# Modulation tiles read earlier by VectorE, with gate1's sum, gate tiles and broadcasts moved up, in a decoder layer on eight cores

## What was changed

VectorE reads modulation tiles up to 28 before it takes the kv latent's sum (26 before), up to 34 before the query latent's norm (28), up to 36 between the two softmaxes (29), up to 38 after the second (31), and the last two after attention. So that group 6 may start, gate1's group is added over the partitions in the second projection, copied to `gg2` by ScalarE, and put into its bank again by a product with the identity after attention. Output tiles no longer wait for modulation tiles. In the routing, gate2's tiles are each used one place earlier. In the experts' part TensorE makes the first half of a unit (broadcast, or the dots of a shared expert) two units ahead, where it was the broadcast one unit ahead.

```diff
@@ -50,12 +50,12 @@
 WT = KD // 2
 G_GATE1, G_SHIFT2, G_SCALE2 = QUARTERS, QUARTERS + 1, QUARTERS + 2
 ADA_TILES = QUARTERS * QT + 3 * WT
-ADA_AT = (26, 28, 29, 31)
-OUT_AFTER = {4: 33, 5: 35, 6: 36, 7: 37}
+ADA_AT = (28, 34, 36, 38)
 G2_RING = 1
 MULTI = 5
 MULTI_AT = (0, 1, 8, 15, 22)
 OUTSIDE = float(2 ** 20)
+AHEAD = 2
 F32 = mybir.dt.float32
 BF16 = mybir.dt.bfloat16
@@ -290,7 +290,7 @@
         v_full = [sem(f"v_full{q}") for q in range(ROWS)]
         w_used, ada_used, ones_ok, c_exp, c_ok = map(sem, ("w_used", "ada_used", "ones_ok", "c_exp", "c_ok"))
         x_sq, x_mm, x_aff, x_root, xr_ok, h_ok = map(sem, ("x_sq", "x_mm", "x_aff", "x_root", "xr_ok", "h_ok"))
-        mod_mm, mod_ok = sem("mod_mm"), sem("mod_ok")
+        mod_mm, mod_ok, gate1_ev, gate1_mm = map(sem, ("mod_mm", "mod_ok", "gate1_ev", "gate1_mm"))
         p1_ev, kv_sq, kv_mm, kv_aff, kv_root, kv_ok = map(sem, ("p1_ev", "kv_sq", "kv_mm", "kv_aff", "kv_root", "kv_ok"))
         q_sq, q_ev, q_mm, q_aff, q_root, q_ok, mv_ev = map(sem, ("q_sq", "q_ev", "q_mm", "q_aff", "q_root", "q_ok", "mv_ev"))
         mq_mm, mq_ev, ql_mm, ql_ev = map(sem, ("mq_mm", "mq_ev", "ql_mm", "ql_ev"))
@@ -347,9 +347,6 @@
             for m, (name, i, width) in enumerate(TILES):
                 if m >= WRING:
                     sp.wait_ge(w_used, m - WRING + 1)
-                if name == "out" and i in OUT_AFTER:
-
-                    sp.wait_ge(ada_used, ada_done(OUT_AFTER[i]))
                 i += G2_RING if name == "gate2" else 0
                 sp.dma_start(w_tile(m)[:, 0:width], args[f"w_{name}"][i]).then_inc(w_full[m % WRING], 16)
             for b in range(2):
@@ -477,6 +474,14 @@
                     for b in range(KKV):
                         last = mm(ps[:, 7, T:2 * T], ones[:, :], kvsq[:, b, :], start=b == 0, stop=b == KKV - 1)
                     last.then_inc(kv_mm, 1)
+                if k == KD // 2 + 2:
+
+                    pe.wait_ge(p1_ev, 7)
+                    pe.wait_ge(ada_used, KD * (G_GATE1 + 1))
+                    for j in range(HS):
+                        last = mm(ps[block_rows(j), 6, :], ones[:, 0:OWN], acc[:, G_GATE1 % 2, j * CB:(j + 1) * CB],
+                                  start=True, stop=True)
+                    last.then_inc(mod_mm, 1)
             def token_sum(col, n, parts, ready, done):
@@ -505,6 +510,7 @@
             last.then_inc(kt_mm, 1)
             pe.wait_ge(mq_ev, 1)
+            pe.wait_ge(gate1_ev, 1)
             for g in range(2):
                 for j in range(HS):
                     last = mm(ps[block_rows(j), 6, g * T:(g + 1) * T], qT[:, g, j, :], mkT[:, g * HS + j, :],
@@ -634,7 +640,11 @@
                 repeated(bank, r, start=False).then_inc(mod_mm, 1)
             pe.wait_ge(ld_wide, 16)
-            mod_wide(G_GATE1, 0, R_GATE1)
+            repeated(0, R_GATE1, stop=False)
+            pe.wait_ge(gate1_ev, 1)
+            for j in range(HS):
+                last = mm(ps[block_rows(j), 0, :], ident[:, j * OWN:(j + 1) * OWN], gg2[:, :], start=False, stop=True)
+            last.then_inc(gate1_mm, 1)
             pe.wait_ge(o_ok, 1)
             own_product("out", 4, lambda k: oT[:, k, :])
             for bank, r in ((5, R_OM), (6, R_PF), (3, R_OF)):
@@ -680,7 +690,7 @@
             pe.wait_ge(csb_ok, 1)
             repeated(7, R_GATE2, stop=False)
-            gate2(0, 3)
+            gate2(0, 4)
             pe.wait_ge(tabs_ok, 1)
@@ -694,7 +704,7 @@
                 if t % 4 == 3:
                     last.then_inc(oht_mm, 1)
             both.then_inc(cnt_mm, 1)
-            gate2(3, 4)
+            gate2(4, 5)
             pe.wait_ge(slots_ok, 1)
             for g in range(OWN // 4):
@@ -704,14 +714,14 @@
                 for t in range(4 * g, 4 * g + 4):
                     last = mm(ps[:, 4 + g % 3, (t % 4) * NK:(t % 4 + 1) * NK], oh1T[:, t, :], slots[:, :], start=True, stop=True)
                 last.then_inc(look_mm, 1)
-            gate2(4, 6)
+            gate2(5, 7)
             pe.wait_ge(gw_ok, 1)
             for t in range(OWN):
                 c0 = (t % 16) * 3 * MULTI
                 last = mm(ps[:, 2 + t // 16, c0:c0 + 3 * MULTI], oh1[:, t, :], gw[:, t, :], start=True, stop=True)
             last.then_inc(gam_mm, 1)
-            gate2(6, KD // 2)
+            gate2(7, KD // 2)
             def broadcast(t):
@@ -749,13 +759,21 @@
             pe.wait_ge(idx_ok, 1)
             pe.wait_ge(gam_ok, 1)
             pe.wait_ge(g2_ok, 1)
+
+            def first_half(n):
+
+                kind, i = UNITS[n]
+                if kind == "own":
+                    broadcast(i)
+                else:
+                    shared_dots(n, i)
+                    shared_sum(i)
+
+            for n in range(AHEAD):
+                first_half(n)
             for n, (kind, i) in enumerate(UNITS):
-                if kind == "multi":
-                    shared_dots(n, i)
-                if n + 1 < len(UNITS) and UNITS[n + 1][0] == "own":
-                    broadcast(UNITS[n + 1][1])
-                if kind == "multi":
-                    shared_sum(i)
+                if n + AHEAD < len(UNITS):
+                    first_half(n + AHEAD)
                 pe.wait_ge(v_full[n % ROWS], 16 * (n // ROWS + 1))
                 if kind == "own":
                     pe.wait_ge(mix_ok, i + 1)
@@ -808,6 +826,8 @@
                 fn(flat(mkT[:, 2 * b:2 * b + 2, :]), ps[:, 3 + b, :], ACT.Copy).then_inc(p1_ev, 1)
             act.wait_ge(p1_ev, 2)
             fn(flat(kvsq[:, :, :]), flat(kvT[:, :, :]), ACT.Square).then_inc(kv_sq, 1)
+            act.wait_ge(mod_mm, G_GATE1 + 1)
+            fn(gg2[:, :], ps[:, 6, :], ACT.Copy).then_inc(gate1_ev, 1)
             act.wait_ge(kv_aff, 1)
             fn(rkv, rkv, ACT.Sqrt).then_inc(kv_root, 1)
@@ -1067,7 +1087,7 @@
             ada(ADA_AT[3], ADA_TILES)
-            dve.wait_ge(mod_mm, 1 + G_GATE1)
+            dve.wait_ge(gate1_mm, 1)
             dve.wait_ge(wide_ev, 1)
             link(tt(om[:, :], ps[:, 0, :], om[:, :], ALU.mult))
             tt(t1[:, :], ps[:, 4, :], om[:, :], ALU.mult)
```

## The program it belongs to

```python
cs = silu(c)
mod = (cs @ w_ada + b_ada).reshape(B, 6, 1, 2048)      # 100 MB of weights for one row
shift1, scale1, gate1, shift2, scale2, gate2 = ...
h = rmsnorm(x, g_pre_mix) * (1 + scale1) + shift1
q_lat, kv_lat, k_rope, mq, mk, mv = split(h @ w_in)
o_mla = mla_group(q_lat, kv_lat, k_rope, ...)          # latent attention, 8 heads
o_moba = moba_group(mq, mk, mv)                        # 8 heads with a distance penalty
o = concat([rmsnorm(o_mla), rmsnorm(o_moba)])
x = x + gate1 * rmsnorm(o @ w_out, g_post_mix)
h2 = rmsnorm(x, g_pre_ffn) * (1 + scale2) + shift2
y2 = peer(h2, ...)      # top 16 of 128 x 128 experts per head; rows of u and v gathered by index
x = x + gate2 * rmsnorm(y2, g_post_ffn)
```

## The kernel as it stood

| | |
|---|---|
| time, median of 3 runs | 747.09 us (746.58 to 747.45) |
| the profiled execution's time | 747.23 us |
| its span, the slowest of 8 cores (core 2) | 745.4 us |
| spans of the cores | 737.7 to 745.4 us |
| PE, DVE, ACT, POOL busy | 67%, 46%, 13%, 13% |
| bytes moved by DMA, mean rate | 243.10 MB, 326 GB/s |
| chain that ended last | DMA 49%, PE 22%, DVE 18% |

### One profiled run, no edit

One profiled execution on the slowest core, in us unless ns is written; L12 is line 12 of the kernel. 1 busy time (PEld: TensorE's weight loads), 2 busy tenths in 40 slices (PEclk: granted clock), 3 DMA queues, 4 the chain that ended last, 5 costly groups with the idle time before them and its releaser, 6 DMA issues.

```text
span 745.4 us, 5928 instructions; the slowest of 8 cores (737.7 to 745.4 us)
## 1 busy us (share of the span) xinstructions
PE 496.6 (67%) x2342; PEld 218.6 (29%) x2342; DVE 344.5 (46%) x560; ACT 96.5 (13%) x227; POOL 95.8 (13%) x119
## 2 busy tenths in 40 slices
PE   0429369969987676787762136847473769868676
PEld 0327247757522222232510001101121413213111
DVE  0855557455544333004677353202990164474544
ACT  2100010100200000023110001101110322322112
POOL 1000000000000000000000000000016253554500
PEclk9859859998876686778866555567566676777655
DMA  8999999999999999987999999999989999999993
GB/s 275 338 345 335 346 340 333 345 339 345 344 341 345 339 335 340 337 288 233 324 339 341 343 348 346 313 344 341 349 300 306 342 343 331 325 346 339 322 339 120
DMA packets 25673, 243.10 MB, mean 326 GB/s; under 512 B 5373, under 2 KB 6141, under 8 KB 6269
## 3 DMA queue, kind: packets, MB, share of 16 engines
q0 software_dynamic: 16560, 145.06, 57.0%
q1 hardware_dynamic: 8496, 97.22, 38.7%
q10 hardware_dynamic: 590, 0.45, 0.2%
HBM read 260.59 MB, written 0.26 MB: 350 GB/s over the span
## 4 chain that ended last, share of the span: by engine, by line
DMA 49%; PE 22%; DVE 18%; issue 4%; ACT 4%; another core or an unknown queue 3%; DVEq 0%; ACTq 0%; POOL 0%; POOLq 0%; SPq 0%
DMA ring<-w_ada 23%; DMA wring<-w_p 12%; DMA wring<-w_pq 7%; DVE u_rows L1215 6%; PE ps L465 5%; DVE acc L954 4%; DMA v_rows<-v_experts,idx_v 4%; DMA wring<-w_out 3%; PE ps L452 2%; PE ps L766 2%; PE ps L734 2%; PE ps L447 1%; PE ps L617 1%; PE ps L723 1%
## 5 line engine op out<-in xcount | busy, mean ns | idle before, releaser
L954 DVE SCALAR_TENSOR_TENSOR acc<-ring,small,acc 128x1024 f32<-128x1024 f32 (+1 forms) x105 | 182.7, 1740 | 106.0 <-DMA ring<-w_ada 103.0
L465 PE MATMUL ps<-wring,hT 128*128 128x512 f32 x128 | 81.2, 793 | 30.2 <-DMA wring<-w_p 29.4
L1215 DVE SCALAR_TENSOR_TENSOR u_rows<-u_rows,ps 128x1024 f32<-128x1024 f32 x64 | 75.5, 1218 | 36.0 <-PE ps L723 24.2
L367 POOL DMA_DIRECT2D ring<-w_ada x40 | 21.8, 547 | 390.3 <-DVE acc L954 389.5
L766 PE MATMUL ps<-v_rows,mixw 128*32 128x512 f32 x256 | 48.9, 846 | 25.3 <-ACT mixw L908 12.6
L452 PE MATMUL ps<-hT,wring 128*128 128x256 f32 x256 | 62.3, 399 | 0.0
L617 PE MATMUL ps<-wring,oT 128*32 128x512 f32 x128 | 25.7, 960 | 46.2 <-DMA wring<-w_out 46.2
L465 PEld LDWEIGHTS ps<-wring,hT 128*128 128x128 f32 x128 | 30.3, 249 | 80.4 <-issue 40.8
L452 PEld LDWEIGHTS ps<-hT,wring 128*128 128x128 f32 x256 | 49.2, 197 | 13.4 <-issue 7.0
L723 PE MATMUL ps<-hbw,sel 96*128 96x512 bf16 x128 | 47.7, 496 | 2.6 <-DVE u_rows L1215 2.1
L447 PE MATMUL ps<-hT,wring 128*128 128x256 f32 x128 | 38.3, 453 | 15.6 <-ACT hT L800 15.6
(11 more groups left out here) (253 smaller groups left out, 459.6 us busy)
## 6 DMA issues: line engine op xcount, KB each, us to landing
ring<-w_ada POOLq DMA_DIRECT2D x40, 2048.0 KB, 29.9
wring<-w_p SPq DMA_DIRECT2D x16, 1408.0 KB, 27.4
wring<-w_out SPq DMA_DIRECT2D x8, 2048.0 KB, 21.5
wring<-w_pq SPq DMA_DIRECT2D x8, 2048.0 KB, 25.0
wring<-w_gate SPq DMA_DIRECT2D x7, 2048.0 KB, 19.0
wring<-w_p SPq DMA_DIRECT2D x8, 1600.0 KB, 26.7
wring<-w_uq SPq DMA_DIRECT2D x3, 1536.0 KB, 9.8
hT<-x_all SPq DMA_DIRECT2D x1, 2048.0 KB, 13.5
```

Of the source, the lines that this page charges most:

```text
L367: pool.dma_start(ring[:, n % RING, :], src).then_inc(ada_full[n % RING], 16)
L465: mm(ps[:, n, :], hT[:, k, t * P:(t + 1) * P], w_tile(m)[:, c * 512:(c + 1) * 512], start=k == 0, stop=k == KD - 1)
L954: ins = stt(a, src, cs[:, k:k + 1], a, ALU.mult, ALU.add)
L1215: stt(half, half, 1.0, flat(ps[:, 1 + 2 * hf:3 + 2 * hf, :]), ALU.mult, ALU.mult, accum_out=dots[:, i, hf:hf + 1]).then_inc(u_dot, 1)
```

## A guess before measuring

The prediction took the kernel to be bound by its transfers. Gains of 8 us (modulation), 0.5 (gate tiles) and 0.5 (broadcasts) gave 747.1 - 9 = 738 us, 731 to 745 in 8 of 10 cases.

## Measured

The edit saved 0.77% of the run time.

The kernel takes 741.11 us (median of 5 runs, 739.55 to 742.28), the kernel before 746.58 us (5 runs, 742.32 to 747.45). The ratio is 0.9923 with a 95% interval of 0.9896 to 0.9951: faster by 5.5 us, where the forecast was 9. All ratios here are those on record for runs outside the chip's slow state; they are not the quotients of the medians, which count every run. The profiled execution took 740.01 us; its slowest core is now core 5, with a span of 738.2 us, where it was core 2 before.

The account below looks back on a forecast made before the run.

Parts of the forecast that it names:

- 8 us from the modulation part: Attention: VectorE reads six more modulation tiles in its idle time, so the modulation queue goes on; 8 us gained.
- 0.5 from the gate tiles: Slices 30 and 31, 300 and 306 GB/s, lack 4.0 us together; earlier gate tiles bring 0.5 us.
- 0.5 from the broadcasts moved ahead: Experts' part: broadcasts moved ahead act where the queues are nearly full already; 0.5 us gained.
- the hole in attention: Slices 18 to 20, attention's serial chain: 288, 233 and 324 GB/s; the modulation queue would go on through it.
- the 9.6 us of transfer missing in that hole: Slices 18 to 20 lack 9.6 us of transfer against 340 GB/s; later waits shrink, 8 us expected back.
- the prediction's list of exceptions: Slices before the experts' part below 337 to 349 GB/s: only 18 to 20, with 288, 233 and 324 GB/s.
- the index chain ends there: Slices 30 and 31: the index chain ends there, so of 4.0 us lacking only 0.5 us is counted.
- the queues are full there: Experts' part: queues nearly full already where the broadcasts are moved ahead, so only 0.5 us is counted.
- The way to the slower side: Attention: VectorE waits in order for tiles 32 to 35; 12 us of new hole less 8 gives 751 us; slower 0.10.

## Review

### Why the prediction was right in its number and wrong in its reason

The forecast was 738 us, 731 to 745, faster with 0.80; 741.11 was measured, against 746.58. The sum that gave 738 was 8 us from the modulation part (VectorE's earlier readings with gate1's early sum), 0.5 from the gate tiles and 0.5 from the broadcasts moved ahead. That it came near was luck: the largest term gave little or nothing, and the two small ones gave nearly all.

**The main cause** of the gain is the pair that was put at 1 us: with gate2's tiles one place earlier and the broadcasts two units ahead, and the modulation part undone, the kernel took 741.86 us, ratio 0.9925 to the kernel before (0.9884 to 0.9965), the whole of the 0.9923 measured for all parts together. With the modulation part alone it took 744.94 us, 0.9974 (0.9946 to 1.0002).

**That the hole in attention would be filled** was right. Between 320 and 340 us the rate on the median core rises from 270 to 346 GB/s, and VectorE's idle 43.1 us before the query latent's norm are gone.

**That 8 of the 9.6 us of transfer missing in that hole would come back as shorter waits later** is the step that failed. The experts' query product ends at 508.5 us, and at 508.8 before (medians of the cores); with the modulation part alone, at 509.0. What was fetched early is lost between attention's end and the query product. The weight ring has four slots; once four query tiles lie in it, SyncE waits 21.3 us for TensorE, and TensorE for the second norm, a serial chain from 454.7 to 472.7 us on the slowest core. Before, the wait was as long, but the queue of the modulation tiles was late: its last tile landed at 465 us, and query tiles were still landing in that time. After, that tile lands at 418 us, the queues run out of allowed work, and the rate in 460 to 480 us falls from 346 to 286 GB/s; in 420 to 440 us, behind a wait of 22.8 us in which output tiles filled the ring until attention was done, it falls from 346 to 308. The prediction had looked at the hole that the change fills, and not at whether the transfers brought forward leave anything to fetch in the next serial stretch. The page before had a sign of that stretch: slice 26 (466 to 484 us), with 313 GB/s, is missing from the prediction's list of exceptions.

That the slots are the reason was tested, on another chip, by giving two query tiles a place in the idle second ring. Then the rate in 460 to 480 us is 337 GB/s, and the kernel with the modulation part takes 748.04 us where the same without it takes 753.74 (ratios to the kernel before on that chip 0.9864 and 0.9943). So with slots the modulation part is worth 5.7 us: less than 8, but of the right kind. The same two kernels without the two slots were not run on that chip; that the part is worth next to nothing there too without them is inferred from the first chip.

**That the gate tiles bring 0.5 us, since "the index chain ends there",** was mis-sized. The index chain does end there, but not all that waited behind the gate tiles is that chain. The first row of v is gathered into the slot of a gate tile, and GpSimd, which issues all gathers in order, stood 6.53 us for it; the last gate tile itself was issued only behind the routing's count. With the gate tiles alone moved up, the rate in 540 to 560 us rose from 278 to 334 GB/s and the last landing came 1.7 us sooner after the query product; with the broadcasts moved too, 1.6 us, and in the whole change 3.3 us. The stretch had lacked some 3.4 us of transfer (278 against 336 GB/s for 20 us), so about half of it reached the end; what became of the rest, and why the whole change gained more, stays open.

**That the broadcasts bring 0.5 us, since the queues are full there,** was mis-sized because it looked at the rate and not at the end. The queues are indeed no faster with the broadcasts alone moved (223.0 us from the query product to the last landing, 222.0 before). But the last dots had stood behind a broadcast that stood behind the product of another unit's row of v. From the last landing to ScalarE's square of the final sum it took 4.4 to 4.7 us in every kernel with the old order, and 2.2 or 2.3 in every one with the new.

**The way to the slower side,** attention held up by modulation tiles to give 751 us, happened in part. On the median core the query projection ended at 339.3 us and not at 326.9, and attention's output was ready at 411.1 and not at 377.0. But it was held up mostly by its own weights, which shared the queues with modulation tiles, and not by VectorE's order: the tile of `w_uk` took 38.7 us from issue to landing, 12.5 before (medians of the cores). That cost next to nothing in itself, as the queues were full meanwhile, and ScalarE had read the output product by 454.6 us (453.7 before).

What stays open: the single terms are not all resolved by time. The gate tiles alone measured 0.997 (0.9938 to 1.0003) and the broadcasts alone 0.9987 (0.9956 to 1.0018); their sizes above are those of the traces, one execution each. Nor do the times exclude that the modulation part brings up to 0.5% by itself, and the traces, in which the query product ends anywhere from 505.3 to 511.4 us without it, exclude 8 us but not 2 or 3.

### What to carry to other kernels

In a kernel bound by transfers, a filled hole is worth something only if the queues have work, and free slots, until the next product that must wait for its last tile; so follow the bytes brought forward through every serial stretch behind the hole, and count the slots there. Late in the kernel there is less room to lose a gain again: look for the transfer that waits for a buffer whose last reader stands at the wrong place in another engine's order, and for what still has to be done after the last landing. And judge by the parts run one at a time: here the sum came near by the wrong terms.

### What the runs showed of the hardware

Two queues together move no more than one: in the changed kernel the median core has 346 GB/s from 320 to 340 us, where GpSimd's and SyncE's queues share, and 344 from 500 to 520 us, where the weight ring's transfers run alone. The Trainium skill says so too ("DMA: Bandwidth & Descriptors", section "Issuing engines are not separate DMA queues": transfers run on the same 16 engines and interleave, whoever starts them), and the traces agree. That fits what the modulation tiles fetched earlier did to attention's weights: the tile of `w_uk` landed 38.7 us after its issue, 12.5 before.

Two chips differed by more than this change is worth: the kernel before took 747.82 us on one (median of 35 runs) and 758.09 us on another (17 runs), 1.4% apart.
